# The S5 stage of one backbone layer: table math on GpSimd, both scan directions on VectorE

## The diff under test

The table math goes from DVE to POOL (all but the reciprocal), and its temporaries share memory with the temporaries of the block matrices. Both directions' chains run on DVE, the operations of the two directions alternating within a step. The table columns that the chains need are copied at their start, so that the chains read no table. The tails of the two directions also run on DVE, one after the other.

```diff
-        T = [A.f32([128, 16, NK]) for _ in range(5)]
-        TI = A.f32([128, 16, NK]).bitcast(I32)
+        _tv = lambda x: x.rearrange("p g m -> p (g m)")[:, 0:16 * NK].rearrange("p (a k) -> p a k", k=NK)
+        T = [_tv(t1), _tv(t2), _tv(Ft), _tv(F2t), _tv(Qt)]
+        TI = _tv(Pt).bitcast(I32)
+        a8c = A.f32([64, 2, 2, G8]); a256c = A.f32([64, 2, 2, G8]); prjc = A.f32([64, 2, G8, 32]); pijc = A.f32([64, 2, G8, 32])
...
-        SE = [DVE, POOL]
+        SE = [DVE, DVE]
+        TG = POOL
...
-            RT = [r_par, r_c5, r_tab]
-            WT = [r_tab]
+            RT = [r_par, r_c5, r_tab, r_pq]
+            WT = [r_tab, r_pq]
...
             OP(ACT, "activation", RT, WT, out=dt_, in_=ldt, func=AF.Exp)
-            TT(DVE, dar, dt_, are, ALU.mult, RT, WT)
+            TT(TG, dar, dt_, are, ALU.mult, RT, WT)
...
-                OP(DVE, "tensor_copy", RT, WT, out=TI, in_=T[2])
+                OP(TG, "tensor_copy", RT, WT, out=TI, in_=T[2])
...
-            TT(DVE, BBs, x1, x2, ALU.subtract, RT, WT)
+            TT(TG, BBs, x1, x2, ALU.subtract, RT, WT)
...
+            scan_ctx = []
+            for d in range(2):
+                dsl = slice(d * G8, (d + 1) * G8)
+                for (dst_, tab_, kk) in [(a8c[:, d, 0], PR, 25), (a8c[:, d, 1], PI, 25), (a256c[:, d, 0], PR, 26), (a256c[:, d, 1], PI, 26)]:
+                    OP(SE[d], "tensor_copy", [r_S[d], r_tab], [r_S[d]], out=dst_, in_=tab_[0:64, dsl, kk])
+                OP(SE[d], "tensor_copy", [r_S[d], r_tab], [r_S[d]], out=prjc[:, d], in_=PR[0:64, dsl, 27:59])
+                OP(SE[d], "tensor_copy", [r_S[d], r_tab], [r_S[d]], out=pijc[:, d], in_=PI[0:64, dsl, 27:59])
...
+            for t in range(31):
+                jj = [(t + 1, t), (30 - t, 31 - t)]
+                X = [(c["S"][:, :, :, :, jj[d][0]], c["S"][:, :, :, :, jj[d][1]]) for d, c in enumerate(scan_ctx)]
+                for d, c in enumerate(scan_ctx):
+                    TT(c["E"], c["tA"], c["a8rb"], X[d][1], ALU.mult, c["RS"], c["WS"])
+                for d, c in enumerate(scan_ctx):
+                    TT(c["E"], c["tB"], c["a8ib"], X[d][1], ALU.mult, c["RS"], c["WS"])
...
-                RS = [r_S[d], r_tab, r_c5]
+                RS = [r_S[d], r_c5]
...
-                for j in steps:
-                    jp = j - 1 if d == 0 else j + 1
-                    Xprev = S[:, :, :, :, jp]
-                    Xc = S[:, :, :, :, j]
-                    TT(E_, tA, a8rb, Xprev, ALU.mult, RS, WS)
-                    TT(E_, tB, a8ib, Xprev, ALU.mult, RS, WS)
-                    TT(E_, Xc, Xc, tA, ALU.add, RS, WS)
-                    TT(E_, Xc[:, 0], Xc[:, 0], tB[:, 1], ALU.subtract, RS, WS)
-                    TT(E_, Xc[:, 1], Xc[:, 1], tB[:, 0], ALU.add, RS, WS)
```

More of the change, by code:

```diff
@@ L789, in build_program @@
             OP(ACT, "activation", RT, WT, out=dt_, in_=ldt, func=AF.Exp)
-            TT(DVE, dar, dt_, are, ALU.mult, RT, WT)
-            TT(DVE, dai, dt_, aim, ALU.mult, RT, WT)
+            TT(TG, dar, dt_, are, ALU.mult, RT, WT)
+            TT(TG, dai, dt_, aim, ALU.mult, RT, WT)
             ktb = kt_sb.unsqueeze(2).broadcast_to([128, 2, G8, NK])
@@ L794, in build_program @@
             c4 = lambda x: x.rearrange("p (d g) -> p d g", d=2).unsqueeze(3).broadcast_to([128, 2, G8, NK])
-            TT(DVE, v4(T[0]), c4(dai), ktb, ALU.mult, RT, WT)
-            TT(DVE, v4(T[1]), c4(dar), ktb, ALU.mult, RT, WT)
+            TT(TG, v4(T[0]), c4(dai), ktb, ALU.mult, RT, WT)
+            TT(TG, v4(T[1]), c4(dar), ktb, ALU.mult, RT, WT)
             OP(ACT, "activation", RT, WT, out=T[1], in_=T[1], func=AF.Exp)
             for (dstT, off) in [(PI, 64.0), (PR, 64.25)]:
-                TS(DVE, T[2], T[0], 1.0 / TWO_PI, off, ALU.mult, ALU.add, RT, WT)
-                OP(DVE, "tensor_copy", RT, WT, out=TI, in_=T[2])
[L801 to L804, removed]
+                TS(TG, T[2], T[0], 1.0 / TWO_PI, off, ALU.mult, ALU.add, RT, WT)
+                OP(TG, "tensor_copy", RT, WT, out=TI, in_=T[2])
+                OP(TG, "tensor_copy", RT, WT, out=T[3], in_=TI)
+                TT(TG, T[2], T[2], T[3], ALU.subtract, RT, WT)
+                TS(TG, T[3], T[2], 0.5, None, ALU.is_gt, None, RT, WT)
+                TT(TG, T[2], T[2], T[3], ALU.subtract, RT, WT)
@@ L805, in build_program @@
                 OP(ACT, "activation", RT, WT, out=T[4], in_=T[2], func=AF.Sin, scale=6.28318)
-                TT(DVE, dstT, T[1], T[4], ALU.mult, RT, WT)
-            TS(DVE, PRSq, PR[:, :, 8:24], sgn[:, 0:1], None, ALU.mult, None, RT, WT)
-            TS(DVE, PISp, PI[:, :, 0:8], sgn[:, 0:1], None, ALU.mult, None, RT, WT)
+                TT(TG, dstT, T[1], T[4], ALU.mult, RT, WT)
+            TS(TG, PRSq, PR[:, :, 8:24], sgn[:, 0:1], None, ALU.mult, None, RT, WT)
+            TS(TG, PISp, PI[:, :, 0:8], sgn[:, 0:1], None, ALU.mult, None, RT, WT)
@@ L809, in build_program @@
             abr, abi = PR[:, :, 24], PI[:, :, 24]
             den, pre, qre, qim, u1, u2 = sm5[:, 3], sm5[:, 4], sm5[:, 5], sm5[:, 6], sm5[:, 7], sm5[:, 8]
-            TT(DVE, den, are, are, ALU.mult, RT, WT)
-            TT(DVE, u1, aim, aim, ALU.mult, RT, WT)
-            TT(DVE, den, den, u1, ALU.add, RT, WT)
+            TT(TG, den, are, are, ALU.mult, RT, WT)
+            TT(TG, u1, aim, aim, ALU.mult, RT, WT)
+            TT(TG, den, den, u1, ALU.add, RT, WT)
             OP(DVE, "reciprocal", RT, WT, out=den, in_=den)
-            TS(DVE, pre, abr, -1.0, None, ALU.add, None, RT, WT)
@@ L816, in build_program @@
[L816 to L824, removed]
+            TS(TG, pre, abr, -1.0, None, ALU.add, None, RT, WT)
@@ L825, in build_program @@
+            TT(TG, u1, pre, are, ALU.mult, RT, WT)
+            TT(TG, u2, abi, aim, ALU.mult, RT, WT)
+            TT(TG, u1, u1, u2, ALU.add, RT, WT)
+            TT(TG, qre, u1, den, ALU.mult, RT, WT)
+            TT(TG, u1, abi, are, ALU.mult, RT, WT)
+            TT(TG, u2, pre, aim, ALU.mult, RT, WT)
+            TT(TG, u1, u1, u2, ALU.subtract, RT, WT)
+            TT(TG, qim, u1, den, ALU.mult, RT, WT)
+            TS(TG, qim, qim, sgn[:, 0:1], None, ALU.mult, None, RT, WT)
             qreb = qre.unsqueeze(2).broadcast_to([128, 16, 16]); qimb = qim.unsqueeze(2).broadcast_to([128, 16, 16])
@@ L826, in build_program @@
             x1 = T[2][:, :, 0:16]; x2 = T[2][:, :, 16:32]
[L827 to L831, removed]
-            TT(DVE, BBs, x1, x2, ALU.subtract, RT, WT)
+            TT(TG, x1, qreb, B1, ALU.mult, RT, WT)
+            TT(TG, x2, qimb, B2, ALU.mult, RT, WT)
+            TT(TG, BB, x1, x2, ALU.add, RT, WT)
@@ L834, in build_program @@
+            TT(TG, x1, qreb, B2, ALU.mult, RT, WT)
+            TT(TG, x2, qimb, B1, ALU.mult, RT, WT)
+            TT(TG, BBs, x1, x2, ALU.subtract, RT, WT)
             for d in range(2):
@@ L899, in build_program @@
                        in_=ps[0:64, 0:448].rearrange("p (r j) -> p r j", r=2))
+            scan_ctx = []
[5 more added lines that the diff above has]
+                OP(SE[d], "tensor_copy", [r_S[d], r_tab], [r_S[d]], out=pijc[:, d], in_=PI[0:64, dsl, 27:59])
+                a8r = a8c[:, d, 0]; a8i = a8c[:, d, 1]
+                scan_ctx.append(dict(E=SE[d], S=Sloc[d], RS=[r_S[d], r_c5], WS=[r_S[d]],
+                                     a8rb=a8r.unsqueeze(1).unsqueeze(3).broadcast_to([64, 2, G8, 7]),
+                                     a8ib=a8i.unsqueeze(1).unsqueeze(3).broadcast_to([64, 2, G8, 7]), tA=stA[d], tB=stB[d]))
+            for t in range(31):
[5 more added lines that the diff above has]
+                    TT(c["E"], c["tB"], c["a8ib"], X[d][1], ALU.mult, c["RS"], c["WS"])
+                for d, c in enumerate(scan_ctx):
+                    TT(c["E"], X[d][0], X[d][0], c["tA"], ALU.add, c["RS"], c["WS"])
+                for d, c in enumerate(scan_ctx):
+                    TT(c["E"], X[d][0][:, 0], X[d][0][:, 0], c["tB"][:, 1], ALU.subtract, c["RS"], c["WS"])
+                for d, c in enumerate(scan_ctx):
+                    TT(c["E"], X[d][0][:, 1], X[d][0][:, 1], c["tB"][:, 0], ALU.add, c["RS"], c["WS"])
             for d in range(2):
@@ L903, in build_program @@
                 S = Sloc[d]
-                RS = [r_S[d], r_tab, r_c5]
+                RS = [r_S[d], r_c5]
                 WS = [r_S[d]]
                 dsl = slice(d * G8, (d + 1) * G8)
[L907 to L911, removed]
-                for j in steps:
-                    jp = j - 1 if d == 0 else j + 1
-                    Xprev = S[:, :, :, :, jp]
-                    Xc = S[:, :, :, :, j]
-                    TT(E_, tA, a8rb, Xprev, ALU.mult, RS, WS)
-                    TT(E_, tB, a8ib, Xprev, ALU.mult, RS, WS)
-                    TT(E_, Xc, Xc, tA, ALU.add, RS, WS)
-                    TT(E_, Xc[:, 0], Xc[:, 0], tB[:, 1], ALU.subtract, RS, WS)
-                    TT(E_, Xc[:, 1], Xc[:, 1], tB[:, 0], ALU.add, RS, WS)
                 jl = 31 if d == 0 else 0
```

(4 more changed lines are left out.)

## The program it belongs to

```python
dt = exp(log_dt); mag = exp(dt * a_re)
ab_re = mag * cos(dt * a_im); ab_im = mag * sin(dt * a_im)
den = a_re**2 + a_im**2; p_re = ab_re - 1.0
q_re = (p_re * a_re + ab_im * a_im) / den
q_im = (ab_im * a_re - p_re * a_im) / den
bb_re = q_re * b_re - q_im * b_im; bb_im = q_re * b_im + q_im * b_re
# for each direction d:
x[t] = ab * x[t-1] + bb @ u[t]          # complex, associative_scan, reverse for d == 1
y = y + Re(c @ x)                        # final states of the context tokens are outputs too
```

## Where the time went without the edit

| | |
|---|---|
| time before, median of 2 | 9313.35 us (9306.09 to 9320.61) |
| profiled execution | 9217.45 us, span 9215.9 us |
| busy over the span | PE 4082.7, DVE 2990.6, ACT 1164.6, POOL 1596.1 us |
| in 3730 to 6750 us (S5 stage) | PE 472.22, DVE 1867.52, ACT 409.27, POOL 1105.52 us of 3020 |
| granted clock there | 0.52 |
| start of DVE's chain in two passes that follow each other | 5000.21 and 5217.14 us |

### Its profile

How to read it: one execution, slowest core, us unless ns; L and a number is a source line. 1 busy time by engine, 2 the same in 40 slices (tenths; PEclk the granted TensorE clock), 3 DMA queues, 4 the chain that set the end, 5 groups by cost and what they waited for, 6 DMA issues and landing times.

```text
span 9215.9 us, 86377 instructions; the slowest of 8 cores (9126.2 to 9215.9 us)
## 1 busy us (share of the span) xinstructions
PE 4082.7 (44%) x28515; PEld 2931.1 (32%) x28712; DVE 2990.6 (32%) x5949; ACT 1164.6 (13%) x2131; POOL 1596.1 (17%) x3261
## 2 busy tenths in 40 slices
PE   0118629489999961111111111111114555577790
PEld 0107518348966630111011110111112222243580
DVE  0010010200000016566666665566652222222115
ACT  0011020410000001111111111111111222200001
POOL 1100000000000003333333333333330000000000
PEclk9999759699999985555555555555557655588895
DMA  9983973165388840000000000000013111066872
GB/s 125 128 126 42 109 116 52 64 93 85 55 121 121 120 64 5 6 8 5 5 5 5 5 5 5 5 5 5 5 17 45 17 13 13 9 95 94 92 105 109
DMA packets 793532, 484.33 MB, mean 53 GB/s; under 512 B 65792, under 2 KB 782912, under 8 KB 789504
## 3 DMA queue, kind: packets, MB, share of 16 engines
q0 software_dynamic: 712304, 350.76, 31.9%
q1 hardware_dynamic: 80784, 128.03, 4.5%
HBM read 789.23 MB, written 40.27 MB: 90 GB/s over the span
## 4 chain that ended last, share of the span: by engine, by line
PE 41%; DVE 14%; POOL 14%; DMA 13%; issue 9%; ACT 7%; another core or an unknown queue 1%; POOLq 1%; DVEq 0%; ACTq 0%; SPq 0%
POOL arena L729 14%; DVE arena L729 13%; PE psf L657 13%; PE psf L551 9%; DMA arena<-w_ada 7%; ACT arena L729 4%; PE psf L1236 4%; DMA arena<-w_pb 2%; ACT arena L463 2%; PE psf L1213 2%; PE psf L1208 1%; PE psf L491 1%; PE psf L859 1%; PE psf L894 1%
## 5 line engine op out<-in xcount | busy, mean ns | idle before, releaser
L729 DVE TENSOR_TENSOR arena<-arena 64x56 f32<-64x56 f32 (+7 forms) x3824 | 1979.9, 518 | 2236.5 <-ACT arena L729 1801.6
L729 POOL TENSOR_TENSOR arena<-arena 64x112 f32<-64x112 f32 (+3 forms) x2848 | 1183.0, 415 | 2237.6 <-ACT arena L729 1421.2
L657 PE MATMUL psf<-arena 128*128 128x256 bf16 (+1 forms) x7057 | 1162.5, 326 | 119.9 <-DVE arena L729 91.0
L657 PEld LDWEIGHTS psf<-arena 128*128 128x128 bf16 x7168 | 702.1, 98 | 580.0 <-issue 118.7
L975 PE MATMUL psf<-arena 64*128 64x64 bf16 (+1 forms) x512 | 111.5, 218 | 1724.1 <-DVE arena L729 1516.9
L551 PE MATMUL psf<-arena 128*64 128x256 bf16 (+1 forms) x6144 | 857.6, 303 | 0.0
L551 PEld LDWEIGHTS psf<-arena 128*64 128x64 bf16 (+1 forms) x6144 | 857.2, 230 | 0.1
L859 PE MATMUL psf<-arena 128*128 128x128 f32 x512 | 121.1, 414 | 1131.2 <-DVE arena L729 1131.2
L975 PEld LDWEIGHTS psf<-arena 64*128 64x128 bf16 x512 | 52.2, 102 | 1754.1 <-issue 1731.5
L729 DVE TENSOR_TENSOR arena<-psf,arena 128x256 f32<-128x256 f32 (+2 forms) x384 | 184.4, 480 | 1110.6 <-PE psf L1236 350.5
L379 POOL DMA_DIRECT2D arena<-w_in x79 | 132.4, 1676 | 2374.2 <-PE psf L551 973.0
(11 more groups left out here) (139 smaller groups left out, 4285.1 us busy)
## 6 DMA issues: line engine op xcount, KB each, us to landing
arena<-w_in POOLq DMA_DIRECT2D x78, 2048.0 KB, 16.0
arena<-w_ada POOLq DMA_DIRECT2D x48, 2048.0 KB, 45.6
arena<-w_o POOLq DMA_DIRECT2D x16, 2048.0 KB, 24.5
arena<-x_own SPq DMA_DIRECT2D x12, 2048.0 KB
arena<-x_aux SPq DMA_DIRECT2D x8, 2048.0 KB
arena<-w_pa POOLq DMA_DIRECT2D x16, 1024.0 KB, 16.5
arena<-w_pb POOLq DMA_DIRECT2D x16, 1024.0 KB, 12.8
y_out<-arena SPq DMA_DIRECT2D x6, 2048.0 KB
```

What stands on the lines that cost most here:

```text
L657: P.op(PE, (lambda e, ps=ps, wv=wv, kc=kc, c2=c2, n0=n0, n=n: e.matmul(ps[:, 0:n], lhsT=wv[:, kc, c2 * 128:(c2 + 1) * 128], rhs=xT[:, kc, ...
L729: P.op(eng, (lambda e, meth=meth, kw=kw: getattr(e, meth)(**kw)), reads=reads, writes=writes)
```

## Forecast, written ahead of the run

No engine is full: sixteen serial S5 passes bound the stage, as lengths on one path. Tables plus 13 and chain part plus 3 make plus 16 us a pass, 256 over 16: 9313 becomes about 9570 us, range 9370 to 9820.

## Timing with the edit

The kernel now needs 1.9% more time.

| | before | changed |
|---|---|---|
| median of the runs | 9315.53 us | 9434.34 us |
| ratio, 95% interval | | 1.0194 (1.0133 to 1.0254) |
| span of the profiled execution | 9215.9 us | 9434.3 us |
| S5 stage, first constant load to first store of final states | 3492.4 us | 3669.4 us |
| one pass | 216.9 us | 227.7 us |

The account below looks back on a forecast made before the run.

Parts of the forecast that it names:

- Tables: Table math of each S5 pass: stays on the path, on the slower POOL, plus 13 us a pass.
- Chains: Both directions alternating on DVE: 310 operations at 260 ns, 81 us, between 205 ns at best and 317 end to end.
- Tails and copies: Chain part on DVE: tails one after the other 28 us, copies 2; with chains 111 us against 108, plus 3.
- Sum: Whole S5 pass: plus 16 us, 256 us over 16 passes, 9313 becoming about 9570 us.
- within 2%: Whole kernel: time within 2% of before, chance 0.34.
- slower by over 2%: Whole kernel: slower than the within-2% case, chance 0.59.
- The rival named: DVE chains overlap down to 205 ns, POOL nearly as fast as DVE: pass gains about 8 us, about 9180; faster 0.07.

## Looking back

### Why the prediction was right, and where two of its terms were off

The main cause: the tables stayed on the path of every pass and went to a slower engine. The prediction said so from ACT's program order: ACT's first exponential of a pass stands behind its output copies of the pass before, and everything of the tables needs it. The trace of the changed kernel agrees: ACT's output copies end at 4995.4 us, its load of the table for `Exp` starts at once, and POOL's first table operation follows at 4997.1. In the changed kernel the table part takes 47.2 us with POOL busy for 36.6 of them and DVE for 0.3, against 29.6 us before. With the table math alone put back on DVE the kernel took 9245.56 us, a ratio of 0.9865 to before, where the whole change has 1.0194; a pass took 209.7 us there, 227.7 with the whole change and 216.9 before. With the tables of the next pass put ahead of the chains, on POOL all the same, the kernel took 8919.70 us, ratio 0.9576, a pass 189.5 us. There 37.5 of the 47.2 us of tables ran beside the chains and cost them 20.8, so hiding them won back about 17 us, about what the slower engine had cost. The rest of that gain, 21.8 us, is the output of a pass, which the same order also took off the path. So POOL cost what it did because nothing ran beside it. That POOL with its work hidden beats DVE in the same order was not shown: an estimate, the 209.7 us with the tables on DVE less the 21.8 of the output, gives about 188 us a pass for DVE too.

The sum, term by term:

- Tables. Forecast plus 13 us a pass, measured plus 17.6. An operation of two tensors and 944 columns took 2.07 us on POOL on the mean, not 1.8, the estimate from a line through 256 and 512 columns; that is 2 us over 8 of them. Two of the eight, whose inputs are both broadcast, took 1.78 us each, the other six 2.17. The scalar operations and conversions were the larger miss, 5.8 us more than on DVE where 3 were forecast: two of them are comparisons that took 2.58 us each, where the others of that size took 0.98 and DVE 0.65. The small operations and the gaps came to some 4 us, against 5.
- Chains. Forecast 81 us for 310 operations at 260 ns, measured 71.1 at 229. The prediction took the middle between 205 ns (half of one direction's rhythm) and 317 (laid end to end), with no row that spoke for it; the rhythm lay near the lower end. With both chains on DVE but one after the other it was 411 ns, exactly what the opening of the chain had shown with POOL idle, so the bound was built on the right number.
- Tails and copies. Forecast 28 and 2 us, measured 27.5 for the tails and 1.7 for the copies on the path. The chain part as a whole came out 7.0 us shorter than before, where plus 3 was forecast: that sign was wrong, and the 9.9 us of the chains are the reason.
- Sum. Plus 16 us a pass forecast, plus 10.8 measured: the chains gave 10 us more than forecast and the tables cost 4 to 5 us more, so part of the closeness is luck. Hence 9570 us forecast and 9434.34 measured (plus 256 forecast over 16 passes, plus 177 measured in the stage), near the lower end of 9370 to 9820, and the outcome on the edge of "within 2%", which had been given 0.34 against 0.59 for slower by over 2%.

The rival named, overlap on DVE down to 205 ns, that would have made the kernel faster, was half true: the overlap came nearly in full, and a pass did gain 7 us in the chains. What the rival needed besides was POOL nearly as fast as DVE when DVE leaves it alone, and there it failed: with POOL undisturbed an operation of 944 columns still took 2.07 us against 1.14. The Trainium skill ("GPSIMD Engine Reference", section 3.1) gives 1.96 times for an elementwise addition of two fp32 tensors at 2048 columns; the trace's 1.81 times at 944 is near that.

### What to carry to other kernels

An offload pays only where the engine that loses the work has something else to do meanwhile; here DVE was busy for 0.3 of the 47.2 us, and the offload cost 17.6 us a pass. So look in the program order of every engine in the loop, ACT's too, for the first operation of the moved block, and try the order first: it may pay without the offload. Two dependent chains of small operations on one engine are worth alternating operation by operation: 71 us here, against 127 one after the other and 85 on two engines side by side. Work put beside such a chain on POOL is hidden but not free: 39.7 us of it (31.9 busy) made the chain 20.8 us longer here.

### What the runs showed of the hardware

- A small DVE operation (64 partitions, 56 or 112 columns of fp32) that waits for the one just before it starts 411 ns after it, and one that waits for the last but one 229 ns after its forerunner, at the same length of its record (about 340 and 245 ns): the records of neighbours overlap. The Trainium skill ("VectorE: DVE Perf Modes", section "The DRAIN you can't avoid") says that the next operation does not start until the pipeline is empty, but also that one that is not held starts earlier; the overlap here agrees with the second. It says too that a semaphore after each of eight copies costs nothing extra. Here each operation waits for an earlier one in either order, and what costs is waiting for the one just before: some 180 ns each.
- The same alternating chain beside two-tensor work of POOL ran at 481 ns an operation, against 226 alone; the records themselves grew, from 339 to 611 ns at 112 columns and from 244 to 483 at 56. In the kernel before, with a wait for the operation just before and POOL's own chain beside it, the step was from 411 to 543 ns. The denser chain lost more, but POOL's operations differ between the two cases, so no run shows that the density is the reason. POOL itself lost little: its operations of 944 columns took 2136 ns on the mean beside the chain and 2073 alone. The Trainium skill ("GPSIMD Engine Reference", section 1) names contention for the shared SBUF interfaces with DVE instructions that have two SBUF inputs, which these all have; the trace agrees in kind, and no run here separates the ports from other causes.
- A comparison with a scalar on POOL took 2.58 us for 944 columns, the multiply-and-add and the conversions 0.97 to 0.98 us; on DVE all of them took 0.65 us.
- An operation of two tensors and 944 columns took 2.17 us on POOL, and 1.78 us where both inputs are broadcast; on DVE both kinds took 1.14 us.
